# adaLN weight tiles in chunks of 256 columns instead of 512, in a streaming encoder layer on eight cores

**Trace summary.** One profiled execution on the slowest core, in us unless ns is written; L12 is line 12 of the kernel. 1 busy time (PEld: TensorE's weight loads), 2 busy tenths in 40 slices (PEclk: granted clock), 3 DMA queues, 4 the chain that ended last, 5 costly groups with the idle time before them and its releaser, 6 DMA issues. The chain is left out here.

```text
span 1670.3 us, 16730 instructions; the slowest of 8 cores (1642.5 to 1670.3 us)
## 1 busy us (share of the span) xinstructions
PE 1429.8 (86%) x7012; PEld 837.5 (50%) x7012; DVE 574.8 (34%) x922; ACT 266.8 (16%) x354; POOL 325.7 (19%) x241
## 2 busy tenths in 40 slices
PE   6899977797988998899998599796666666999997
PEld 3377953365765895778774133332444443222222
DVE  3333344421212332223243011486777775000002
ACT  2112233211121221122232000011111110000001
POOL 0233400111121221222210000003223223232230
PEclk9788878899999998999999799898999999999998
DMA  9988448776575546576569989576999999999995
GB/s 298 313 261 260 142 127 275 257 253 218 214 280 211 194 139 221 179 262 215 194 211 288 297 277 307 178 253 223 336 341 335 343 334 343 334 341 339 336 342 207
DMA packets 102987, 437.41 MB, mean 262 GB/s; under 512 B 15752, under 2 KB 16016, under 8 KB 81424
## 3 DMA queue, kind: packets, MB, share of 16 engines
q1 hardware_dynamic: 71408, 260.41, 47.0%
q0 software_dynamic: 23040, 167.78, 29.3%
q10 hardware_dynamic: 8464, 8.15, 1.7%
HBM read 430.72 MB, written 5.57 MB: 261 GB/s over the span
## 5 line engine op out<-in xcount | busy, mean ns | idle before, releaser
L178 POOL TENSOR_TENSOR weight_lo<-weight_raw,weight_hi 128x1024 fp32r<-128x1024 f32 x66 | 158.6, 2412 | 585.5 <-ACT weight_hi L167 585.3
L167 ACT ACTIVATE weight_hi<-weight_raw 128x1024 fp32r<-128x1024 f32 x162 | 171.5, 1059 | 582.3 <-PE psum L322 184.9
L1359 PE MATMUL psum<-expert_rows,group_weights 128*32 128x512 f32 x640 | 243.7, 598 | 6.2 <-DVE group_weights L1406 5.1
L1349 PE MATMUL psum<-token_hi,pick_token 128*128 128x512 f32 x320 | 135.2, 422 | 86.0 <-DVE hidden L1395 77.1
L1395 DVE CUSTOM_DVE_ANT_0 expert_rows<-expert_rows,psum 128x2048 f32<-128x2048 f32 x80 | 183.1, 2288 | 65.1 <-DMA expert_rows<-in_expert_u,expert_index 63.8
L229 PE MATMUL psum<-weight_raw,const_cond 128*32 128x512 f32 x768 | 139.5, 665 | 41.1 <-DMA weight_raw<-in_w_ada 40.8
L178 DVE TENSOR_TENSOR weight_lo<-weight_raw,weight_hi 128x1024 fp32r<-128x1024 f32 x96 | 122.5, 1283 | 142.0 <-ACT weight_hi L167 141.4
L322 PE MATMUL psum<-xm_hi,weight_hi 128*128 128x264 f32 x800 | 166.7, 290 | 3.8 <-POOL weight_lo L178 1.9
L322 PE MATMUL psum<-xm_lo,weight_hi 128*128 128x264 f32 x800 | 164.4, 287 | 0.0
L322 PE MATMUL psum<-xm_hi,weight_lo 128*128 128x264 f32 x800 | 163.9, 287 | 0.0
L1359 PEld LDWEIGHTS psum<-expert_rows,group_weights 128*32 128x32 f32 x640 | 63.6, 110 | 185.8 <-issue 150.7
(11 more groups left out here) (230 smaller groups left out, 1393.6 us busy)
## 6 DMA issues: line engine op xcount, KB each, us to landing
weight_raw<-in_w_ada SPq DMA_DIRECT2D x192, 512.0 KB, 7.7
weight_raw<-in_w_gate SPq DMA_DIRECT2D x64, 512.0 KB, 5.9
weight_raw<-in_w_kv SPq DMA_DIRECT2D x48, 512.0 KB, 6.0
weight_raw<-in_w_query_in SPq DMA_DIRECT2D x32, 512.0 KB, 8.3
weight_raw<-in_w_branch SPq DMA_DIRECT2D x32, 512.0 KB, 7.7
weight_raw<-in_w_out SPq DMA_DIRECT2D x32, 512.0 KB, 5.3
weight_raw<-in_w_peer_query SPq DMA_DIRECT2D x32, 512.0 KB, 4.8
weight_raw<-in_w_kv_first SPq DMA_DIRECT2D x16, 512.0 KB, 8.4
```

What stands on the lines that cost most here:

```text
L167: act.activation(self.hi[j % SPLIT][:], self.raw[:, n % RAW], ACT.Copy).then_inc(self.rounded, 1)
L178: eng.tensor_tensor(self.lo[j % SPLIT][:], self.raw[:, n % RAW], self.hi[j % SPLIT][:].bitcast(F32), ALU.subtract).then_inc(self.divided[w ...
L1349: pe.matmul(out, one, x_hi[:, at], start=True, stop=False)
L1359: mm = pe.matmul(c.bank(n)[g * QUAD:(g + 1) * QUAD, :], wide_w[:, t, :], rows[:, i % RING, n * WIDE:(n + 1) * WIDE], start=(t < GROUPS), s ...
```

**Old kernel.**

- time, median of 3 runs: 1672.28 us (1669.54 to 1771.48)
- span of the profiled execution, slowest core: 1670.3 us
- spans of the 8 cores: 1642.5 to 1670.3 us
- granted TensorE clock, mean of die 0 / die 1: 0.940 / 0.949
- TensorE busy: 1429.8 us (86%)
- weight loads busy (beside TensorE): 837.5 us (50%)
- adaLN matmuls (x768): busy: 139.5 us
- TensorE's waits for adaLN weight tiles, 0 to 100 us: 11.3 us, 10 times
- the same, 100 to 900 us: 25.6 us, 11 times
- mean HBM read rate: 261 GB/s

**Computes.**

```python
def _adaln(c, w_ada, b_ada):
    h = jax.nn.silu(c) @ w_ada + b_ada
    return jnp.split(h[:, None, :], 6, axis=-1)

def _block(...):
    sh1, sc1, g1, sh2, sc2, g2 = _adaln(c, w_ada, b_ada)
    xm = _rmsnorm(x, norm_mix) * (1 + sc1) + sh1
    fq, fk, fv, logf, bq, bk, bv, ga, gb = _mixer_inputs(xm, w_in, b_forget)
    ...
    x = x + g1 * (merged @ w_out)
    xf = _rmsnorm(x, norm_ffn) * (1 + sc2) + sh2
    x = x + g2 * _peer(xf, w_query, sub_keys, expert_u, expert_v)
```

**Change tried.** The adaLN weights are packed so that a tile of the same 512 KB holds four chunks of input rows, 256 columns wide. The first four tiles of a block make its left 256 columns, the other four its right 256. Each tile has four matmuls, one to each column group. Number and size of the transfers, the ring, the schedule and the bank's final content stay.

```diff
+NARROW = TILE // 4
@@ multiply_tile
         w = self.ws.next_whole(pe)
-        for kk in range(KPT):
-            chunk = i * KPT + kk
-            q = chunk % 4
-            mm = pe.matmul(bank[q * QUAD:(q + 1) * QUAD, :], self.cond_act[:, chunk, :], w[:, kk * WIDE:(kk + 1) * WIDE],
-                           start=(chunk < 4), stop=(chunk >= DC - 4), skip_group_check=True)
+        half, step = divmod(i, DC // 4)
+        at = slice(half * NARROW, (half + 1) * NARROW)
+        for q in range(4):
+            mm = pe.matmul(bank[q * QUAD:(q + 1) * QUAD, at], self.cond_act[:, step * 4 + q, :], w[:, q * NARROW:(q + 1) * NARROW],
+                           start=(step == 0), stop=(step == DC // 4 - 1), skip_group_check=True)
         mm.then_inc(self.ws.whole_used, 1)
@@ host layout
+def quad_tiles(w):
+
+    d, n = w.shape
+    return np.ascontiguousarray(w.reshape(DC // 4, 4, P, n // NARROW, NARROW).transpose(3, 0, 2, 1, 4)).reshape(-1, P, TILE)
...
-        "w_ada": wide_tiles(a["w_ada"][0]),
+        "w_ada": quad_tiles(a["w_ada"][0]),
```

**Outcome.** The edit saved 1.4% of the run time.

The changed kernel takes 1650.1 us (median of 4 runs, 1649.0 to 1701.1). The ratio to the kernel before is 0.986, with a 95% interval of 0.9819 to 0.990. The profiled executions span 1670.3 us before and 1645.9 us after. The forecast was 1662 us, with 1651 as the low end; the gain is twice as large as forecast.

What follows compares the result with a forecast made beforehand. TensorE was taken to bound the kernel from 85 to 900 us, the weight DMA before. Gains of 5 and 8 us make 13, less 3 us of longer waits leaves 10: 1672 - 10 = 1662 us, range 1651 to 1673.

Steps and rivals of the forecast that it cites:

- the length of the runs: adaLN tile runs on TensorE: three tiles go from 1.91 to about 1.49 us, 0.42 us gained; even runs gain nothing.
- 19 x 0.42 = 8 us: After the stage beside the queries: eight runs of seven tiles and eleven of three gain 0.42 us each, 8 us.
- 5 us: Five blocks beside the first K/V parts, at clock 0.81: ten odd runs gain about 0.5 us each.
- some 3 us of it turn into longer waits: TensorE reaches the same weight tiles sooner, having already waited 25.6 us for them; some 3 of 13 us gained are lost.
- a lower clock as its rival: Denser column groups lower the clock two hundredths over 800 us, costing about 17 us: 1679 us; slower by over 2%: 0.02.

**Why the prediction was wrong.**

The prediction was 1662 us (1651 to 1673), 10 us less than before; measured were 1650.1 us and a ratio of 0.986 (0.9819 to 0.990). On the profiled executions' slowest cores it was 24.3 us. The direction and one of the two causes were right; the other cause was missing.

- **The main cause has two halves of similar size.** (a) Each adaLN matmul uses one of TensorE's four column groups. Before, a tile used two of them and its neighbour the other two, and such a pair ran side by side (one tile took 1.05 us, six 2.78). A tile that feeds all four leaves no half-filled pair at the end of an odd run (a run is a row of adaLN weight tiles with nothing of TensorE's between them): about 10 us in the mixing stage and 3 us beside the first K/V parts, the pieces of the first K/V product between adaLN tiles. (b) The granted clock beside the K/V parts, from 70 to 210 us, was 0.81 on cores 0 to 3 before and is 1.00 on all cores after. Before, cores 0 to 3 took 142 us for this stage and cores 4 to 7 127 us; after, all take 123 to 125 us. That is another 14 us on the slowest core.
- **Right: the length of the runs.** It was forecast from a product that already used four groups that odd runs would gain 0.42 us and even ones nothing. Measured: one tile 1.05 to 0.64 us, three 1.91 to 1.50, six 2.78 to 2.80. With the new packing and the narrow matmuls but two groups a tile, three tiles took 1.92 us again; with the old packing and four groups, 1.50. So the groups do it, not the packing or the size of the instructions.
- **Wrong in size: "19 x 0.42 = 8 us" for the mixing stage.** TensorE's busy time on adaLN there fell from 70.5 to 60.0 us as the mean over the cores, by 10.5 us. The prediction counted eight runs of seven tiles and eleven of three; the last of the eleven has two tiles. The ten runs of three gave 4.1 us. The seventh tiles gave 4.8 us instead of 8 x 0.42 = 3.4: each waits for its DMA and runs alone, and where TensorE is then at half clock it takes 1.92 us before (10 of 64) and 1.08 after (9 of 64), otherwise mostly 1.05 and 0.64. One of the runs of six, counted as no gain, is broken up by waits for the DMA into three or four tiles and lone ones on most cores, and gave 1.1 us; the other runs of six gave the remaining 0.4. Between the slowest cores of the two profiles alone the fall is 7.6 us (68.7 to 61.1).
- **A little too high: "5 us" beside the K/V parts.** On cores 4 to 7, at full clock both times, adaLN's busy time in that stage fell from about 24.8 to 20.5 us and the stage from about 127.5 to 124.5. At the clock of 0.81 that the 5 us were reckoned for, no core ran the new form there.
- **Wrong: "some 3 us of it turn into longer waits".** TensorE's waits for adaLN tiles between 100 and 900 us were 25.6 us before and 24.0 after on the slowest cores, 21.8 and 21.5 as means. The mixing stage fell by 13.3 us, from 687.0 to 673.7 as means over the cores: 10.5 us less busy on adaLN, 4.4 less on everything else, 1.7 more idle. The 4.4 came as the granted clock of the stage rose from 0.945 to 0.961. Part of that is the 0.81 of cores 6 and 7 before, from about 224 to 400 us, which no core had after. It can't be put down to the change without more runs: with the new form in blocks 0 to 7 alone, six cores were at 0.81 in the mixing stage until 381 us, and in a kernel with four groups in all blocks but the old packing, four were.
- **The step that failed: the clock was taken as given.** The prediction used the 0.81 beside the K/V parts as a fixed price, "about 0.5 us each: 5 us", and feared a lower clock as its rival. It had a row of one core only. The windows of the other cores in the same trace had it already: cores 4 to 7 ran the same instructions at 1.00 in 127 us. The runs showed that the change takes the 0.81 out of this stage, worth 142 less 127 us on the cores that had it.
- **What sets that clock.** With the new form in blocks 0 to 7 alone the ratio was 0.9848 (0.977 to 0.9926), although the runs there gain only some 3 us. With the new form in blocks 0 to 2 alone, which all run before the K/V parts and end no earlier, it was 0.9893 (0.9865 to 0.992): 1664.8 to 1666.9 us beside 1680.6 to 1686.2 for the kernel before. With the new form in blocks 8 to 23 alone, six of eight cores were still at 0.81 and took 142 us. Over all profiles, one execution of each kernel, those with four column groups a tile in blocks 0 to 2 show no core at 0.81 beside the parts (0 of 32 cores, in four kernels); those with two groups there show 16 of 32, in three kernels of four. The fourth of these, with the new form in blocks 3 to 7 alone, had all its cores at 0.99 or 1.00. So the form of the first three blocks alone is shown to shorten the kernel, and in its trace the clock beside the parts is up; it isn't the only way to have it up, and four executions on each side can't say how often the clock falls in either. Nor does it keep the 0.81 out of the whole kernel: two of those four kernels have it later, in the mixing stage.
- **What fits, but isn't shown.** In these first blocks TensorE waits for DMA between tiles. The new form is done sooner with each tile, and the granted clock from 30 to 66 us is 0.55 instead of 0.79, so TensorE spends most of that stretch at the lower of its two levels, 1.2 GHz, and comes up to 2.4 GHz only with the parts. This costs nothing there, as the DMA is the limit (DMA share 0.98 in both). How that history keeps the 0.81 away is open. Core by core it doesn't decide: within one execution, that of the new packing with two column groups a tile, a core at 0.91 in the 40 us ahead of the parts and one at 0.79 stayed at 1.00, while another at 0.79 fell to 0.81. The Trainium skill (TensorE: Matmul & The Clock Gate, section Part 1: The HAM clock gate) says that activity releases a throttle which is on by default; the 0.55 of the less busy form agrees. Core by core the busy time doesn't show it, as a lower clock also makes it longer: of the cores with the old form in these blocks, one was busy for 22.1 of the 36 us at 0.84 and another for 27.3 at 0.67. The same section of the Trainium skill describes a peak-current limiter that takes a whole die to 13/16 of the clock once a third core on that die runs dense matmuls. The level agrees with the 0.81 here. The condition doesn't by itself: after the change all eight cores were 99.9% busy from 85 to 130 us at 1.00, and with the new form in blocks 8 to 23 cores 0 and 1 stayed at 1.00 while 2 and 3 were at 0.81.

**What to carry to other kernels.**

When small products share TensorE through its column groups, count the groups that one tile fills, and how many tiles in a row come: the gain of a fuller tile is in the odd runs and in the lone tiles that a wait leaves, also where the schedule has an even run, and nothing in even runs that stay whole. Read the granted clock of every core stage by stage before using a duration as a price; where the same instructions run at 0.81 on one die and at 1.00 on the other, what the change does to that difference can be as large as the rest of its gain. Ask in which stage a lower clock falls: it cost 15 us where TensorE was busy for 141 of 142 us. And a stage that waits for the DMA is not worth zero: how TensorE is loaded in it can change the clock of the next one.

**What the runs showed of the hardware that was not expected.**

- A change to the first 66 us, in which TensorE waits for the DMA, took 1.1% off the kernel (0.9893, 0.9865 to 0.992) through the clock of the 140 us after it.
- The clock of 0.81 came in pairs of cores (0 and 1, 2 and 3, 4 and 5, 6 and 7) and not always for a whole die. Beside the K/V parts it was on cores 0 to 3; 0, 1 and 4 to 7; or 2 to 7. Its price there was the same each time, 142 us against 127 to 129.
- It also came in the mixing stage, up to 381 to 505 us: on cores 6 and 7 before the change, and on six, four, four and two cores in four of the other kernels. Its price there was not fixed: with four groups a tile and the old packing the cores at 0.81 took as long as the others (669.1 to 686.5 us and 668.3 to 686.2), with the new packing and two groups they took 703.3 us on average against 690.3.
- The clock did not follow the time at which the parts start: 65 to 69 us in all eight kernels, with and without the 0.81.
